# Index scores: heads taken four at a time after every second strip, low products over 64 rows

### What does this kernel compute?

```python
u = rms_norm(h, norm_gain[layer])
proj = jnp.einsum('bsd,de->bse', u, w_in[layer])       # q, k, v, z of two branches, q_ix, k_ix, w_ix, gates
...
n_sel = min(TOPK_MAX, s // 4)
visible = kpos[None, :] < (qpos[:, None] // CHUNK + 1) * CHUNK
dots = jnp.einsum('bqhd,bsd->bqhs', qi, k_idx).astype(jnp.float32) * IDX_DIM ** -0.5
score = jnp.einsum('bqhs,bqh->bqs', jax.nn.relu(dots), wi)
score = jnp.where(visible[None], score, -jnp.inf)
top_val, top_idx = lax.top_k(score, n_sel)
...
h = h + jnp.einsum('bsd,de->bse', mixed, w_out[layer])
```

### Which lines change?

Heads are taken in groups of four, after strips 1, 3, 5 and 7. A group has first the four products of all 128 rows with `kix_hi`, then four products with `kix_lo` over only the 64 rows that hold the high part of the queries; rows alternate between the halves from head to head. The product of the two low parts is no longer formed. What ScalarE and VectorE do, and its order, is unchanged.

```diff
             def dots(qi, s):
+
                 def f():
-                    for h in (2 * s, 2 * s + 1):
+                    heads = range(2 * s - 2, 2 * s + 2)
+                    for h in heads:
                         n = IDX_HEADS * (qi - 1) + h
                         if n == 0:
                             pe.wait_ge(kix_lo_ready, 2)
@@
                         if n >= 4:
                             pe.wait_ge(relu_ready, n - 3)
-
-                        q = area_r[:, 16 + h, P * qi:P * qi + P]
-                        o_ = attn[h % 4][:, 0:WQ[qi]]
-                        nc.tensor.matmul(o_, q, kix_lo[:, 0:WQ[qi]], start=True, stop=False)
-                        nc.tensor.matmul(o_, q, kix_hi[:, 0:WQ[qi]], start=False, stop=True).then_inc(dots_done, 1)
-                return f
+                        nc.tensor.matmul(attn[h % 4][:, 0:WQ[qi]], area_r[:, 16 + h, P * qi:P * qi + P],
+                                         kix_hi[:, 0:WQ[qi]], start=True, stop=False)
+
+                    for h in heads:
+                        rows_ = HALVES[h % 2]
+                        nc.tensor.matmul(attn[h % 4][:, 0:WQ[qi]], area_r[rows_, 16 + h, P * qi:P * qi + P],
+                                         kix_lo[rows_, 0:WQ[qi]], start=False, stop=True).then_inc(dots_done, 1)
+                return f if s % 2 else None
```

### What does the profiler show before the change?

How to read it: one execution, slowest core, us unless ns; L and a number is a source line. 1 busy time by engine, 2 the same in 40 slices (tenths; PEclk the granted TensorE clock), 3 DMA queues, 4 the chain that set the end, 5 groups by cost and what they waited for, 6 DMA issues and landing times.

```text
span 1574.1 us, 19961 instructions
## 1 busy us (share of the span) xinstructions
PE 1561.9 (99%) x7105; PEld 1308.1 (83%) x7105; DVE 833.8 (53%) x1225; ACT 570.7 (36%) x850; POOL 15.8 (1%) x35
## 2 busy tenths in 40 slices
PE   8999999999999999999999999999999999999998
PEld 8898888888888888888888888888888888888886
DVE  6964678322225666555665554655555544434332
ACT  6543333222233445433444332334332433323232
POOL 0000000000000000000000000000000000000000
PEclk9999999999999999999999999999999999999999
DMA  7333223333333333333334333333333523253223
GB/s 231 94 107 94 81 81 107 96 102 97 94 93 104 105 107 117 102 116 103 99 113 143 105 115 103 98 112 117 104 115 103 187 94 101 98 201 120 100 101 120
DMA packets 98523, 176.39 MB, mean 112 GB/s; under 512 B 11296, under 2 KB 25136, under 8 KB 97840
## 3 DMA queue, kind: packets, MB, share of 16 engines
q1 hardware_dynamic: 94256, 160.34, 34.0%
q0 software_dynamic: 3040, 13.63, 2.3%
q10 hardware_dynamic: 1184, 1.84, 0.3%
HBM read 156.90 MB, written 8.39 MB: 105 GB/s over the span
## 4 chain that ended last, share of the span: by engine, by line
PE 96%; DMA 1%; DVE 1%; ACT 1%; issue 0%; SPq 0%; ACTq 0%; DVEq 0%
PE proj L1214 28%; PE proj L1216 28%; PE proj L1215 28%; PE attn L1214 4%; PE attn L1215 4%; PE attn L1216 4%; DMA stage<-in_w_in 1%; PE attn L1374 1%; PE attn L1373 1%; ACT junk L472 0%; PE attn L1406 0%; PE attn L1398 0%; DVE area L773 0%; DVE u_lo L783 0%; ACT u_hi L452 0%
## 5 line engine op out<-in xcount | busy, mean ns | idle before, releaser
L1214 PE MATMUL proj<-u_hi,w_hi 128*128 128x512 f32 (+1 forms) x1528 | 589.4, 386 | 2.7 <-DVE u_lo L783 2.2
L1215 PE MATMUL proj<-u_lo,w_hi 128*128 128x512 f32 (+1 forms) x1528 | 589.1, 386 | 0.0
L1216 PE MATMUL proj<-u_hi,w_lo 128*128 128x512 f32 (+1 forms) x1528 | 589.0, 386 | 0.0
L730 DVE TENSOR_TENSOR w_lo<-stage,w_hi 128x1024 fp32r<-128x1024 f32 x266 | 323.7, 1223 | 429.9 <-ACT w_hi L419 428.2
L419 ACT ACTIVATE w_hi<-stage 128x1024 fp32r<-128x1024 f32 x266 | 280.4, 1057 | 425.4 <-PE proj L1216 270.1
L1214 PEld LDWEIGHTS proj<-u_hi,w_hi 128*128 128x128 f32 x1528 | 287.5, 188 | 57.9 <-DVE w_lo L730 2.1
L1216 PEld LDWEIGHTS proj<-u_hi,w_lo 128*128 128x128 f32 x1528 | 287.2, 188 | 55.2
L1215 PEld LDWEIGHTS proj<-u_lo,w_hi 128*128 128x128 f32 x1528 | 287.4, 188 | 54.3
L1216 PE MATMUL proj<-w_hi,u_lo 128*128 128x512 f32 x256 | 99.7, 389 | 0.0
L1215 PE MATMUL proj<-w_lo,u_hi 128*128 128x512 f32 x256 | 99.6, 389 | 0.0
L1214 PE MATMUL proj<-w_hi,u_hi 128*128 128x512 f32 x256 | 99.6, 389 | 0.0
(11 more groups left out here) (202 smaller groups left out, 1444.3 us busy)
## 6 DMA issues: line engine op xcount, KB each, us to landing
stage<-in_w_in SPq DMA_DIRECT2D x207, 512.0 KB, 3.7
stage<-in_w_out SPq DMA_DIRECT2D x32, 512.0 KB, 3.6
x_in<-turned SPq DMA_DIRECT2D x256, 40.0 KB, 1.9
stage<-in_w_branch_sb SPq DMA_DIRECT2D x16, 512.0 KB, 3.6
stage<-in_w_branch_sa SPq DMA_DIRECT2D x16, 512.0 KB, 3.8
o_scratch<-og POOLq DMA_DIRECT2D x16, 256.0 KB, 2.3
hres<-in_x POOLq DMA_DIRECT2D x1, 4096.0 KB, 14.2
xs<-in_x SPq DMA_DIRECT2D x7, 512.0 KB, 7.5
```

What stands on the lines that cost most here:

```text
L730: V.tensor_tensor(w_lo[:, s % RING, :, :], stage[:, s % 2, :, :], w_hi[:, s % RING, :, :].bitcast(F), ALU.subtract).then_inc(strip_lo, 1)
L1214: nc.tensor.matmul(out_, a_hi, b_hi, start=start, stop=False, skip_group_check=free)
L1215: nc.tensor.matmul(out_, a_hi, b_lo, start=False, stop=False, skip_group_check=free)
L1216: return nc.tensor.matmul(out_, a_lo, b_hi, start=False, stop=stop, skip_group_check=free)
```

### How fast was the old version?

| what | value |
|---|---|
| time, median of 3 runs | 1574.88 us |
| profiled execution: its own time / its span | 1575.72 us / 1574.1 us |
| TensorE matmul busy | 1561.9 us, 99% of the span |
| TensorE weight load busy | 1308.1 us, 83% |
| VectorE / ScalarE busy | 833.8 us (53%) / 570.7 us (36%) |
| granted TensorE clock | 0.998 of full speed |
| chain that ended last, by engine | TensorE 96%, DMA 1%, VectorE 1%, ScalarE 1% |

### What was expected?

The prediction took TensorE to bound the kernel where the change acts. Idle time of 8.8 us less a saving of 3.2 gave +5.6 us, 1580.5; it predicted 1580.7 us, range 1578.3 to 1584.8.

### What happened to the run time?

Run time went up by 0.68%.

The changed kernel takes 1585.16 us (median of 5 runs, 1584.85 to 1586.82) against 1575.0 us (5 runs of the kernel before, 1574.73 to 1575.59): ratio 1.0068, 95% interval 1.0057 to 1.0079. That is 10.2 us slower, where 5.7 were forecast, and outside the range. The profiled execution of it, the slowest of the five, took 1586.82 us and has a span of 1585.2 us, 11.1 above the span of before; its granted clock is 0.996 against 0.998.

What follows compares the result with a forecast made beforehand.

Steps and rivals of the forecast that it cites:

- the side: Whole kernel: slower by over 0.2%, chance 0.89; within 0.2% 0.08, faster by over 0.2% 0.03.
- the place: Ends of the three index-score chunks: heads 12 and 13, ready only after strip 7, delay the projection banks' evacuation.
- the chain: After the last full products, ScalarE needs first low product (0.3), two relus, strip split (1.06), one evacuation (0.60 us).
- what the wait hides: Behind each chunk's last group: 2.7, 2.9 and 3.2 us of idle TensorE, 8.8 us in all, charged as loss.
- the saving of 3.2 us: Three groups per query block: paired half-row products save two product times each, 3.2 us in all.
- rival of no overlap at all: Low products in the groups: half-row products don't overlap, nothing is saved, 1583.7 us; no separate chance given.

### Why was the prediction partly right and where it was wrong?

**Main cause.** The kernel got slower because ScalarE works in program order, and its relus of heads 12 and 13 stand ahead of the evacuation of the projection banks. The change delivers those heads after strip 7 in place of strip 6, so TensorE waits for the first bank at the end of three chunks: 2.15, 2.31 and 2.46 us, 6.9 us in all, and behind some of these waits it runs at its lower clock, 1.6 us more each time. With the relus of heads 12 and 13 moved behind the evacuation and all else as in the change, the kernel took 1575.82 us beside 1574.77 for the kernel before (ratio 1.0005, 0.9996 to 1.0015). With only those two heads issued late in the kernel before, it took 1579.95 beside 1575.54, and its waits add up to 4.3 us.

**Right: the side, the place and the chain.** The prediction named heads 12 and 13 coming late, and behind them two relus, a strip split and one evacuation as what TensorE would wait for, at the end of three chunks. From the end of the last strip to the restart of TensorE it said 0.48 + 2.7 us for the first; the trace has 145.09 to 148.31, 3.22. The second and third took 3.71 (197.97 to 201.68) and 4.18 us (250.69 to 254.87). Less the four product times that stood there before (0.48, 0.71, 0.91), this is 9.0 us where 8.8 were forecast.

**Wrong, a term too high: what the wait hides.** The prediction charged the whole delay behind the last groups, 8.8 us, as a loss. But the last group has four heads, of which two formerly had their products after strip 6, 0.48, 0.71 and 0.91 us, and these now run inside the delay. So 2.1 us of the delay is work that left another place, and the idle time that TensorE really adds is 9.0 - 2.1 = 6.9 us, what the waits say.

**Wrong, a term with the wrong sign: the saving of 3.2 us.** The prediction took off two product times for each group of four half-row products outside the waits. They do run side by side: four more of them per group cost 4.25 us in the kernel as a whole, about two product times a group (0.22, 0.34 and 0.48 us by width). The step that failed was to count that saving without the price of going from whole rows to half rows and back. It is 0.4 us a group, about what the pairing saves (0.26 us at 256 columns, 0.37 at 384, 0.43 at 512). At 256 columns a group is 0.15 us longer than with full rows, at 384 and 512 it is even: 0.5 us lost in the three groups of 256 columns outside the wait, where 3.2 were to be saved. In the last groups half rows gained nothing either: with full rows, and all else as in the change, the three delays were 3.03, 3.53 and 3.99 us, 0.2 shorter each. The Trainium skill, "TensorEngine Tiling (Array Packing)", Key Properties, says that to change the tiling mode, as against the tile, drains TensorE, and that tiles work independently of each other. The trace agrees in what it can show: 0.4 us a group at the changes, and pairs at half price. The prediction's rival of no overlap at all, 1583.7 us, is not what happened, though it is nearer to the time.

**Wrong, a term that was missing: the clock.** Behind the waits of 2.15 and 2.46 us, but not behind the one of 2.31, the distance of matmuls went from 0.23 to 0.43 us for eight of them, and the granted clock of five microseconds was 0.66. These are the two levels, 2.4 and 1.2 GHz. Each stretch costs 1.6 us. The Trainium skill, "TensorE: Matmul & The Clock Gate", Part 1, says that the ratio of the clock gate is binary and that idleness brings it down. The distances agree with the first, as one is nearly twice the other; with the second the traces agree in most cases, as the wait of 2.31 us shows.

**The sum.** For the profiled run: 6.9 (idle) + 3.2 (two stretches at the lower clock) + 0.5 (half rows) = 10.6 of the 11.1 us between the spans. The other 0.5 arises before the index scores begin, about what TensorE waited longer there for the low part of the inputs (2.8 against 2.2 us), which no part of the change touches. For the median run, 10.2 us, the split is less sure. The five timed runs fall into two sets, 1584.85 to 1585.16 us at a mean clock of 0.997 and 1586.58 to 1586.82 at 0.996, and one stretch at the lower clock more or less would make that difference. The profiled run, of the second set, has three: the two above and one after a wait until 31.78 us, which the profiled run of the kernel before has as well. Which of them the first set lacks was not traced, so its clock term is 1.6 or 3.2 us.

### What carries over to other kernels?

When a producer's results are bundled, look at every engine that consumes them in program order: what stands behind the first consumer, and does anything there free a buffer for the bottleneck? Here the groups inside the chunk cost nothing (1574.79 us with full rows and the order repaired), and only the last one, ahead of the evacuation, did. Products over half the rows are worth it only in runs long enough to pay for two changes of the array: four of 384 or 512 columns only broke even, and four of 256 lost 0.15 us. And price a new idle gap on TensorE at more than its length, since the clock can fall behind it.

### What did the runs show of the hardware that was not expected?

- Idle gaps of about two microseconds in an otherwise busy TensorE were followed by a stretch at 1.2 GHz in most cases and not in all: in the changed kernel after 2.15, 2.46 and, early on, 2.56 us but not after 2.31; with full rows after 1.92 and 2.02 but not 1.95; in the kernel before after 1.92. After gaps of at most 1.6 us, with heads 12 and 13 late in the kernel before, there was none in the profiled run. The length of the gap alone does not decide between neighbours; what does was not settled. The clock fell not in the gap but about 1.0 us after the restart at 148.31, and 0.3 us after that at 254.87.
- The stretch behind the early gap cost the profiled run of the kernel before more than a microsecond (ten matmuls of 384 columns at 0.32 in place of 0.17 us), and the profiled runs with ScalarE's order repaired, where that gap is 0.7 us, lack it. That would account for a microsecond or so between runs of one kernel, but it is not shown, as one run of each was traced.
- Two products over 64 rows each, in different halves of the array and into different banks, start together and take the time of one (four more of them: 0.22 us at 256 columns, where four full ones take 0.48), while a change from whole to half rows and back took 0.4 us together, at each of the three widths.
